# All 64 gate blocks in one stretch, with the gathered rows held back meanwhile

## The chip, the cores and the metric

The kernel runs on one core of a Trainium2 chip. The metric is the device time of one execution in microseconds (us); it was 2382.42 us before (median of three runs, 2381.3 to 2387.97). Everything is float32.

## The reference, cut to what matters

One layer of a hybrid block: four parallel mixers over 512 latent and 256 context tokens, an output projection, and then a PEER feed-forward stage, which is the only part that the change concerns:

```
def peer_ffn(f, wq, k1, k2, u_tab, v_tab):          # blocks of 128 tokens
        q = (fb @ wq).reshape(PEER_BLOCK, PEER_HEADS, 2, PEER_DK // 2)
        s1 = einsum('thd,kd->thk', q[:, :, 0], k1);  s2 = einsum('thd,kd->thk', q[:, :, 1], k2)
        v1, i1 = top_k(s1, 16);  v2, i2 = top_k(s2, 16)
        cand = v1[..., :, None] + v2[..., None, :];  cand_idx = i1[..., :, None] * N_KEYS + i2[..., None, :]
        top, pos = top_k(cand, 16);  idx = take_along_axis(cand_idx, pos)
        gate = softmax(top)
        act = gelu(einsum('thkd,td->thk', u_tab[idx], fb)) * gate
        return einsum('thk,thkd->td', act, v_tab[idx])
```

There are 512 tokens, 8 heads with 16 chosen experts each (128 pairs for a token), and 16384 experts, each with one row of 1024 numbers in `peer_u` and one in `peer_v`. After it come a gated residual and a last RMSNorm.

## The kernel before, in words

The PEER stage treats its 512 tokens in two ways at once.

**Gathered half (tokens 0 to 255).** For each pair number p % 128 of token tile p // 128, GpSimd fetches by an indirect DMA one row of `peer_u` for each of the 128 tokens (512 KB), VectorE multiplies it with the token's features and sums (`dot_product`, L1799 to L1802), ScalarE applies GELU to 16 such dots at a time (`gathered_dots`, L1181 to L1184), GpSimd fetches the rows of `peer_v` in the same manner, and VectorE adds them with their weights (`accumulate`, L1804 to L1815). All fetches, 512 of 512 KB each, are issued on GpSimd's queue in the order of their use (L1248 to L1263) into five buffers: a fetch waits until the row five before it has been used (`row_used`). The `peer_v` rows run LAG = 24 steps behind the `peer_u` rows, so that between them one row of each kind is used in turn.

**Dense half (tokens 256 to 511).** TensorE computes the dots of these 256 tokens with all 16384 experts (`expert_dots`, 64 calls, the "dense dots"), with `peer_u` streamed by SyncE into a ring of three 512 KB buffers. ScalarE's GELU writes them to `gS`. Then 64 **gate blocks** of four tokens each set the gate: VectorE makes the one-hot matrix O1 of the first key times the gate weight (L1783 to L1787, four instructions of 128x128 for a block), ScalarE makes the one-hot matrix O2 of the second key (`distances`, four instructions at L1197, and `one_hot_e2`, one at L1201), TensorE multiplies the two (`gate_block`, four products of 128x128x128, recorded at L348 as eight instructions), and VectorE multiplies the result from PSUM into `gS` (L1789 to L1792). O1, O2, `away` and the PSUM bank have two buffers each. Last come the **V rows**: `expert_sum` streams `peer_v` through the same ring of three buffers on SyncE's queue and adds 128 blocks of 128 experts into four PSUM banks, four products of 128x512 for a block (eight recorded instructions).

**Order of ScalarE in the gate stretch.** `distances(n)` waits for the end of TensorE's block n - 2, since it overwrites that block's buffers. ScalarE's loop issues `distances(n + 1)` ahead of `one_hot_e2(n)`:

```
            for n in range(NBLK):
                if n + 1 < NBLK:
                    distances(n + 1)
                    a.all_but(BLK_T)
...
                one_hot_e2(n)
```

**Order of TensorE.** 64 `expert_dots`, then the two transposes of the chosen indices (`ix0`, `ix1`), 64 `gate_block`, a wait until VectorE has read the last two gate blocks, 128 `expert_sum`. One queue, no other work between.

**Order of VectorE.** One loop over p (L1846 to L1858), written out by hand: in each step a gathered dot, some steps of the routing (top-k) of the later token tiles, from p = 104 on two steps of the generator `dense_gates` (a step builds O1 for block n and multiplies in block n - 1; 65 steps, so 33 turns of the loop), and one gathered sum. The generator's first step waits at L1778 until ScalarE has read the last dense dots. After the loop VectorE does the final sums and norms (`final_sum`, `final_row`).

**SyncE's queue** holds the ring loads in order; a load waits until TensorE has released its buffer, and the first three V blocks are loaded during the gate stretch. In the middle of the V rows it also loads some tiles for the end (`last_rows`, L896 to L901).

Of the kernel before, what the change touches and what calls it, by code (L numbers as in the profile page):

```python
# [15 lines left out]
ALU = mybir.AluOpType  # L16
# [3 lines left out]
P = 128  # L20
# [16 lines left out]
BLK_T = 4  # L37
# [2 lines left out]
ROWS_IN = 5  # L40
NROWS = 2 * P
LAG = 24
GATES_FROM, GATES_A_STEP = 104, 2
S_BANKS = 6

DOTS_AT = {9: 0, 20: 1, 31: 2, 41: 3, 51: 4, 61: 5}
EXPS_AT = {10: 1, 25: 2, 43: 3}
GATE_DOTS_AT = {20: 6, 52: 7}


COL_TILES = ([(128 * j, "a") for j in range(4)] + [(OFF_B + 128 * j, "u") for j in range(2)]
# [42 lines left out]
def build_program(nc, A, out):  # L94
    ctx = ExitStack()
    with ctx:
        sem_cache = {}

        def sem(name):
            if name not in sem_cache:  # L100
                sem_cache[name] = ctx.enter_context(nc.semaphore(name))
            return sem_cache[name]
# [8 lines left out]
        def at(kb, *shape):  # L111

            n = int(np.prod(shape))
            v = arena[:, int(kb * 256):int(kb * 256) + n]
            names = "abcd"[:len(shape)]
            if len(shape) == 1:
                return v
            return v.rearrange(f"p ({' '.join(names)}) -> p {' '.join(names)}",
                               **{k: s for k, s in zip(names, shape)})

        def bank(b, *shape):
            n = int(np.prod(shape)) if shape else 512
            v = psum[:, b * 512:b * 512 + n]
            if len(shape) < 2:
                return v
            names = "abcd"[:len(shape)]
            return v.rearrange(f"p ({' '.join(names)}) -> p {' '.join(names)}",
                               **{k: s for k, s in zip(names, shape)})
# [125 lines left out]
        O1 = [at(192 + 2 * i, BLK_T, P) for i in range(2)]  # L254
        away = [at(196 + 2 * i, BLK_T, P) for i in range(2)]
        idxT = [at(0.5 + 1.5 * a, 3, P) for a in range(2)]
# [19 lines left out]
        def own(name, shape, dt=F32):  # L276
            return ctx.enter_context(nc.sbuf_tensor(name, shape, dt))

        iota16 = own("iota16", [P, 16])
        iota128 = own("iota128", [P, P])  # L280
# [42 lines left out]
        def full(e, name):  # L323

            b, k = use_of[name]
            e.wait_ge(bank_full[b], k)
            return b
# [4 lines left out]
        def row_of_u(p):  # L332

            return p if p < LAG else 2 * p - LAG
# [574 lines left out]
        def _(e):  # L909
            a = Engine(e, "act")  # L910
# [32 lines left out]
            for g in range(NTILE):  # L943
                c = 1 if g < NCTX else 0
# [69 lines left out]
            for j, (_, part) in enumerate(COL_TILES):  # L1014
# [5 lines left out]
                elif part in "zv":  # L1020
                    t = (j - 6) if part == "v" else (j - 14)
# [159 lines left out]
            def gathered_dots(n):  # L1181
                e.wait_ge(sem("row_used"), row_of_u(16 * n + 15) + 1)
                x = dots[:, n % 3, :]
                act(x, x, ACT.Gelu_apprx_tanh).then_inc(sem("dots_ready"), 1)  # L1184
# [7 lines left out]
            def distances(n):  # L1192
                t = n * BLK_T % P
                if n >= 2:
                    full(e, f"blend{n - 2}")
                for c in range(BLK_T):
                    a.do(act(away[n % 2][:, c, :], iota128[:, :], ACT.Abs, scale=-1.0,  # L1197
                             bias=idxT[n * BLK_T // P][:, 1, t + c:t + c + 1]))

            def one_hot_e2(n):  # L1200
                act(O2[n % 2].rearrange("p t j -> p (t j)"), away[n % 2].rearrange("p t j -> p (t j)"), ACT.Relu,  # L1201
                    scale=-1.0, bias=one_c).then_inc(sem("o2_ready"), 1)
# [20 lines left out]
# [4 lines that stand above are left out]
                else:  # L1227
                    a.sync()
                one_hot_e2(n)
                if n in GATE_DOTS_AT:  # L1230
                    gathered_dots(GATE_DOTS_AT[n])
            for n in range(8, 16):
                gathered_dots(n)
            for i in range(NLAT):
                e.wait_ge(sem("fin_sum"), i + 1)
# [31 lines left out]
        def _(e):  # L1267
            v = Engine(e, "dve")

            def free(b):  # L1270
                e.sem_inc(bank_free[b], 1)

            def signal(name):
                e.sem_inc(sem(name), 1)  # L1274

            tt, ts, stt, cp = e.tensor_tensor, e.tensor_scalar, e.scalar_tensor_tensor, e.tensor_copy
# [3 lines left out]
            def bc(ap, shape):  # L1280
                return ap.to_broadcast(shape)
# [488 lines left out]
            def dense_gates():  # L1770

                for a in range(2):
                    b = full(e, f"ix{a}")
                    v.step(cp(idxT[a].rearrange("p s t -> p (s t)"), bank(b)[:, 0:3 * P]))  # L1774
                    free(b)
                    signal("idxT")
                for m in range(HALF - S_BANKS, HALF):
                    e.wait_ge(bank_free[use_of[f"S{m}"][0]], owed_at[f"S{m}"])  # L1778
                for n in range(NBLK + 1):
                    if n < NBLK:  # L1780
                        if n >= 2:
                            full(e, f"blend{n - 2}")
                        for t in range(BLK_T):  # L1783
                            a, c = divmod(n * BLK_T + t, P)
                            last = ts(O1[n % 2][:, t, :], iota128[:, :], idxT[a][:, 0, c:c + 1], idxT[a][:, 2, c:c + 1],  # L1785
                                      ALU.is_equal, ALU.mult)
                        last.then_inc(sem("o1_ready"), 1)  # L1787
                    if n:
                        b = full(e, f"blend{n - 1}")  # L1789
                        x = gS2[:, :, :, (n - 1) * BLK_T:n * BLK_T]  # L1790
                        tt(x, x, bank(b, BLK_T, P).rearrange("p t (h j) -> p h j t", h=2), ALU.mult)\  # L1791
                            .then_inc(bank_free[b], 1)  # L1792
                    yield
# [5 lines left out]
            def dot_product(p):  # L1799
                x = row_landed(row_of_u(p))  # L1800
                e.tensor_tensor_reduce(x, x, f_tok[p // P], 1.0, 0.0, ALU.mult, ALU.add,  # L1801
                                       dots[:, p // 16 % 3, p % 16:p % 16 + 1]).then_inc(sem("row_used"), 1)  # L1802

            def accumulate(p):  # L1804
                n = p // 16
                if p % 16 == 0:
                    e.wait_ge(sem("dots_ready"), n + 1)
                    v.step(tt(dots[:, n % 3, :], dots[:, n % 3, :], gw[:, p // P, p % P:p % P + 16], ALU.mult))
                x = row_landed(row_of_v(p))
                w, acc = dots[:, n % 3, p % 16:p % 16 + 1], accS[p // P]  # L1810
                if p % P == 0:
                    ts(acc, x, w, None, ALU.mult).then_inc(sem("row_used"), 1)
                else:
                    e.wait_ge(sem("row_used"), row_of_v(p - 1) + 1)
                    stt(acc, x, w, acc, ALU.mult, ALU.add).then_inc(sem("row_used"), 1)  # L1815

            def final_sum(i):
                if i < 2:
                    e.wait_ge(sem("row_used"), row_of_v(P * i + P - 1) + 1)
                    v.step(tt(accS[i], accS[i], gate2, ALU.mult))  # L1820
                else:
                    for c in range(2):
                        b = full(e, f"acc{2 * (i - 2) + c}")
                        v.step(tt(accS[i][:, c * 512:(c + 1) * 512], bank(b), gate2[:, c * 512:(c + 1) * 512], ALU.mult))
                        free(b)
                v.step(tt(accS[i], accS[i], hfin[i], ALU.add))
                v.step(e.tensor_tensor_reduce(fsq, accS[i], accS[i], 1.0, 0.0, ALU.mult, ALU.add, stat[:, i:i + 1]))
                signal("fin_sum")
# [11 lines left out]
            def other_routes():  # L1840
                for i in range(1, NLAT):
                    e.wait_ge(sem("s_ready"), 4 * (i + 1))
                    yield from route(i)

            routes, gates = other_routes(), dense_gates()
            for p in range(NROWS + LAG):  # L1846
                if p < NROWS:
                    dot_product(p)
                for _ in range(8 if p < LAG else 6):
                    next(routes, None)  # L1850
                if p >= GATES_FROM:
                    for _ in range(GATES_A_STEP):
                        next(gates, None)
                if p >= LAG:
                    accumulate(p - LAG)
                if p == NROWS - 8:
                    e.wait_ge(sem("last_rows"), 16 * 6)
                    final_sum(0)  # L1858
# [76 lines left out]
```

## Time and profile before

| | us |
|---|---|
| median of three runs | 2382.42 |
| the profiled execution, its own time | 2387.76 |
| its span, first to last instruction | 2386.0 |
| TensorE busy in the span | 1969.1 |
| VectorE busy in the span | 1424.3 |
| ScalarE busy in the span | 407.4 |
| GpSimd busy in the span | 596.4 |
| bytes moved by DMA | 478.45 MB |

The profile is of one execution. "Granted clock" is TensorE's clock as a share of 2.4 GHz. A row of the timeline gives a start, a length, the engine, the line and in brackets how long the engine stood idle before it and which event is taken to have ended that. For an instruction with several waits the event named is the one that came last by the records. The DMA share is the mean busy share of the core's 16 DMA engines. The buffers of the kernel lie in one tensor, so nearly every tile is called `arena`: go by lines.

### The profile page before, as it was taken

The numbers are of one execution on the slowest core, as the hardware profiler recorded it, in microseconds if no ns is written. First come the engines' busy times: TensorE is split into PE (matmuls) and PEld (weight loads), VectorE is DVE, ScalarE is ACT, GpSimd is POOL, SyncE is SP. The second block draws the span as 40 slices with busy tenths as digits, with TensorE's granted clock in tenths as the row PEclk, the third lists the DMA queues.
The fourth block names the chain that finished last, engine by engine and source line by source line (L and its number), as shares of the span: only waits on it lengthen the run. The fifth ranks groups of instructions, "written<-read, shape, count | busy, mean of one in ns | idle before, by whom it ended". The sixth has DMA issues, their size and how long they took to land.

```text
span 2386.0 us, 22688 instructions
## 1 busy us (share of the span) xinstructions
PE 1969.1 (83%) x8228; PEld 1328.5 (56%) x8228; DVE 1424.3 (60%) x2731; ACT 407.4 (17%) x827; POOL 596.4 (25%) x518
## 2 busy tenths in 40 slices
PE   6799899658888889999999999955455999979980
PEld 2368563147777776446888888744444444434430
DVE  2453645564444441288599976667767566656677
ACT  1301313321111122111101010024443000000000
POOL 0000000000000000003144536543323645645453
PEclk9898999879999989999999999965555999999995
DMA  9111004310000015007598989963444999999996
GB/s 366 45 53 45 27 18 177 106 45 1 1 1 1 1 41 216 27 0 239 207 349 336 392 297 408 399 254 123 133 131 141 392 409 406 406 409 403 409 386 219
DMA packets 126816, 478.45 MB, mean 201 GB/s; under 512 B 14304, under 2 KB 15200, under 8 KB 123632
## 3 DMA queue, kind: packets, MB, share of 16 engines
q0 software_dynamic: 73728, 268.47, 30.1%
q1 hardware_dynamic: 52976, 208.52, 22.9%
q8 instruction: 66, 1.08, 0.2%
q14 instruction: 46, 0.38, 0.0%
HBM read 470.63 MB, written 6.31 MB: 200 GB/s over the span
## 4 chain that ended last, share of the span: by engine, by line
PE 42%; DMA 25%; DVE 19%; issue 6%; POOL 4%; ACT 3%; SPq 0%; DVEq 0%; ACTq 0%
PE psum L348 41%; DMA arena<-in_peer_v,idxG 10%; DMA arena<-in_peer_u,idxG 9%; POOL arena L1251 4%; DMA arena<-in_peer_ut 3%; DVE arena L1815 3%; DVE arena L1785 3%; DVE arena L1801 2%; DVE arena L1380 1%; DVE arena L1591 1%; DVE arena L1791 1%; DMA arena<-in_pos 1%; DVE arena L1593 1%; ACT arena L949 1%; DVE arena L1563 1%
## 5 line engine op out<-in xcount | busy, mean ns | idle before, releaser
L348 PE MATMUL psum<-arena 128*128 128x128 f32 (+6 forms) x8010 | 1940.1, 408 | 332.9 <-DVEq L1274 73.7
L348 PEld LDWEIGHTS psum<-arena 128*128 128x128 f32 (+2 forms) x8010 | 1302.2, 203 | 963.2 <-issue 579.2
L1251 POOL DMA_INDIRECT arena<-in_peer_u,idxG x256 | 317.9, 1242 | 1579.6 <-ACTq L917 1079.1
L1815 DVE SCALAR_TENSOR_TENSOR arena<-arena 128x1024 f32<-128x1024 f32 x254 | 325.8, 1283 | 130.7 <-DMA arena<-in_peer_v,idxG 121.1
L1801 DVE CUSTOM_DVE_ANT_0 arena<-arena 128x1024 f32<-128x1024 f32 x256 | 313.1, 1223 | 124.9 <-DMA arena<-in_peer_u,idxG 124.6
L1251 POOL DMA_INDIRECT arena<-in_peer_v,idxG x256 | 278.0, 1086 | 180.3 <-DVE arena L1801 133.8
L1591 DVE COPY_PREDICATED arena<-levels,psum 128x512 f32<-128x512 uint8 x60 | 43.9, 731 | 123.2 <-PE psum L348 123.2
L1189 ACT ACTIVATE arena<-psum 128x512 f32<-128x512 f32 x64 | 38.2, 597 | 411.0 <-PE psum L348 411.0
L1197 ACT ACTIVATE arena<-iota,arena 128x128 f32<-128x128 f32 x256 | 81.7, 390 | 145.2 <-PE psum L348 135.2
L1791 DVE TENSOR_TENSOR arena<-arena,psum 128x512 f32<-128x512 f32 x64 | 44.0, 687 | 75.9 <-PE psum L348 75.4
L1184 ACT ACTIVATE arena<-arena 128x16 f32<-128x16 f32 x16 | 3.4, 211 | 484.4 <-DVE arena L1801 484.4
L1126 ACT ACTIVATE arena<-psum 128x512 f32<-128x512 f32 x72 | 43.0, 597 | 215.1 <-PE psum L348 215.1
L1785 DVE TENSOR_SCALAR arena<-iota,arena 128x128 f32<-128x128 f32 x256 | 71.3, 365 | 0.5 <-DVE arena L1774 0.5
L1593 DVE COPY_PREDICATED arena<-levels,psum 128x512 f32<-128x512 uint8 x72 | 51.5, 715 | 16.7 <-PE psum L348 16.7
L1201 ACT ACTIVATE arena<-arena 128x512 f32<-128x512 f32 x64 | 45.1, 706 | 0.0
L351 PE MATMUL psum<-arena 128*128 128x128 f32 x218 | 32.2, 295 | 13.9 <-DVEq L1274 7.3
L1358 DVE SCALAR_TENSOR_TENSOR arena<-arena 128x512 f32<-128x512 f32 x60 | 39.8, 750 | 0.0
L351 PEld LDWEIGHTS psum<-arena 128*128 128x128 f32 x218 | 26.5, 151 | 23.2 <-DVEq L1274 9.9
L1363 DVE TENSOR_TENSOR arena<-psum,arena 128x48 f32<-128x48 f32 x1 | 0.2, 207 | 65.4 <-PE psum L348 65.4
L1755 DVE TENSOR_REDUCE arena<-arena 128x8 f32<-128x128 f32 x4 | 1.1, 286 | 52.2 <-ACTq L917 52.2
L1676 DVE MAX8 v<-arena 128x8 f32<-128x128 f32 x64 | 14.3, 280 | 29.1 <-ACTq L917 28.7
L1172 ACT ACTIVATE arena<-psum 128x512 f32<-128x512 f32 x16 | 9.6, 597 | 108.6 <-PE psum L348 108.6
(210 smaller groups left out, 797.6 us busy)
## 6 DMA issues: line engine op xcount, KB each, us to landing
arena<-in_peer_ut SPq DMA_DIRECT2D x128, 512.0 KB, 6.4
arena<-in_peer_v SPq DMA_DIRECT2D x128, 512.0 KB, 6.7
arena<-in_ada_w SPq DMA_DIRECT2D x16, 1024.0 KB, 5.3
arena<-in_w_in SPq DMA_DIRECT2D x25, 512.0 KB, 3.2
arena<-in_ada_w SPq DMA_DIRECT2D x4, 2048.0 KB, 13.5
arena<-in_wqT SPq DMA_DIRECT2D x16, 512.0 KB, 4.2
h_scratch<-arena SPq DMA_DIRECT2D x8, 512.0 KB, 6.3
arena<-in_peer_u,idxG POOLq DMA_INDIRECT x256, 8.0
```

The lines of the kernel that those rows point to most:

```text
L348: return pe.matmul(o, l, r, start=start, stop=stop, **k)
L351: return pe.transpose(o, i, mat(IDENT))
L1126: a.step(act(Ri[d].rearrange("p a b c -> p (a b c)"), bank(b), ACT.Copy))
L1197: a.do(act(away[n % 2][:, c, :], iota128[:, :], ACT.Abs, scale=-1.0, bias=idxT[n * BLK_T // P][:, 1, t + c:t + c + 1]))
L1201: act(O2[n % 2].rearrange("p t j -> p (t j)"), away[n % 2].rearrange("p t j -> p (t j)"), ACT.Relu, scale=-1.0, bias=one_c).then_inc(sem(" ...
L1251: e.indirect_dma_start(rows_in[row % ROWS_IN], None, table, bass.IndirectOffsetOnAxis(ap=idxG[:, tile, c:c + 1], axis=0))\
L1591: v.do(e.copy_predicated(q4(Xi[d]), bc(levels[:, lx, :].unsqueeze(1), [P, 4, P]), bank(b1, 4, P)))
L1593: v.do(e.copy_predicated(q4(Yi[d]), bc(levels[:, ly, :].unsqueeze(1), [P, 4, P]), bank(b2, 4, P)))
L1785: last = ts(O1[n % 2][:, t, :], iota128[:, :], idxT[a][:, 0, c:c + 1], idxT[a][:, 2, c:c + 1], ALU.is_equal, ALU.mult)
L1791: tt(x, x, bank(b, BLK_T, P).rearrange("p t (h j) -> p h j t", h=2), ALU.mult)\
L1801: e.tensor_tensor_reduce(x, x, f_tok[p // P], 1.0, 0.0, ALU.mult, ALU.add, dots[:, p // 16 % 3, p % 16:p % 16 + 1]).then_inc(sem("row_used ...
L1815: stt(acc, x, w, acc, ALU.mult, ALU.add).then_inc(sem("row_used"), 1)
```

## The change

The gate blocks are no longer spread over 33 turns of VectorE's loop. When p reaches 104, VectorE runs the whole generator at once, 65 steps with no gathered dot and no gathered sum between. The gathered work of those turns comes after the last gate block. O1 of a block is now made by two instructions of 128x512 (compare, then multiply by the gate weight, with a wait between), in place of four of 128x128 that do both. On ScalarE the GELUs of gathered dots 6 and 7 move from behind blocks 20 and 52 to behind the last block. The first gate block still waits for the same events as before, ScalarE's instructions for O2 and TensorE's order are the same, and so are SyncE's and GpSimd's.

```
-GATES_FROM, GATES_A_STEP = 104, 2
+GATES_FROM = 104
-GATE_DOTS_AT = {20: 6, 52: 7}
...
                 one_hot_e2(n)
-                if n in GATE_DOTS_AT:
-                    gathered_dots(GATE_DOTS_AT[n])
-            for n in range(8, 16):
+            for n in range(6, 16):
                 gathered_dots(n)
...
-                        for t in range(BLK_T):
-                            a, c = divmod(n * BLK_T + t, P)
-                            last = ts(O1[n % 2][:, t, :], iota128[:, :], idxT[a][:, 0, c:c + 1], idxT[a][:, 2, c:c + 1],
-                                      ALU.is_equal, ALU.mult)
-                        last.then_inc(sem("o1_ready"), 1)
+                        a, c = divmod(n * BLK_T, P)
+                        shape, x = [P, BLK_T, P], O1[n % 2]
+                        v.do(tt(x, bc(iota128[:, :].unsqueeze(1), shape),
+                                bc(idxT[a][:, 0, c:c + BLK_T].unsqueeze(2), shape), ALU.is_equal))
+                        v.sync()
+                        tt(x, x, bc(idxT[a][:, 2, c:c + BLK_T].unsqueeze(2), shape), ALU.mult)\
+                            .then_inc(sem("o1_ready"), 1)
...
-                if p >= GATES_FROM:
-                    for _ in range(GATES_A_STEP):
-                        next(gates, None)
+                if p == GATES_FROM:
+                    for _ in gates:
+                        pass
```

## Rows read from the trace of the kernel before

**Rows 1.** Page: TensorE's granted clock in 40 slices of 59.65 us

```profile
PEclk9898999879999989999999999965555999999995
```

**Rows 2.** Windows: gate stretch, V rows, and after them; busy time (instructions)

```profile
core 0: us, PE busy (x) PEld busy (x) DVE busy (x) ACT busy (x) POOL busy (x), PEclk, DMA share, GB/s
1580.00:1841.00 261.00, 130.72 (x513) 114.02 (x513) 184.98 (x420) 120.49 (x321) 81.41 (x64) 0.50 0.40 129
1841.00:2315.00 474.00, 453.42 (x1023) 190.37 (x1024) 296.69 (x360) 1.51 (x7) 259.44 (x235) 0.98 1.02 402
2315.00:2364.00 49.00, 0.81 (x2) 0.00 (x0) 38.87 (x35) 1.79 (x3) 31.34 (x26) 0.56 0.84 302
```

**Rows 3.** Timeline: one and a half blocks out of the gate stretch

```profile
1643.67 2.05 PE L348 MATMUL psum<-arena 128*128 128x128 f32 x8 [2.03 <-issue]
...
1645.76 1.28 ACT L1197 ACTIVATE arena<-iota,arena 128x128 f32<-128x128 f32 x4 [2.18 <-PE psum L348]
...
1646.94 0.71 ACT L1201 ACTIVATE arena<-arena 128x512 f32<-128x512 f32 x1
...
1647.74 2.05 PE L348 MATMUL psum<-arena 128*128 128x128 f32 x8 [2.03 <-DVE arena L1785]
1649.83 1.28 ACT L1197 ACTIVATE arena<-iota,arena 128x128 f32<-128x128 f32 x4 [2.18 <-PE psum L348]
```

**Rows 4.** Waits in the gate stretch, 1577 to 1841

```profile
ACT arena L1197 <- PE psum L348: 135.2, 62, 2.2
...
PE psum L348 <- DVE arena L1785: 60.8, 30, 2.0
```

**Rows 5.** Timeline: first and last gate block, and what follows

```profile
1582.57 2.05 PE L348 MATMUL psum<-arena 128*128 128x128 f32 x8 [13.13 <-ACT arena L1201]
...
1835.13 3.75 PE L348 MATMUL psum<-arena 128*128 128x128 f32 x16 [2.03 <-DVE arena L1785]
...
1840.94 13.43 PE L348 MATMUL psum<-arena 128*128 128x512 f32 x24 [2.06 <-issue]
1840.96 1.28 DVE L1815 SCALAR_TENSOR_TENSOR arena<-arena 128x1024 f32<-128x1024 f32 x1
```

**Rows 6.** Line L1801 (gathered dots) in windows; each two records

```profile
1580.00:1841.00 261.00, 39.28 (x64) 0.50 0.40 129
1841.00:2315.00 474.00, 143.22 (x232) 0.98 1.02 402
2315.00:2364.00 49.00, 3.70 (x6) 0.56 0.84 302
```

**Rows 7.** Line L1815 (gathered sums) in windows; each one record

```profile
1580.00:1841.00 261.00, 40.96 (x33) 0.50 0.40 129
1841.00:2315.00 474.00, 149.12 (x116) 0.98 1.02 402
2315.00:2364.00 49.00, 34.76 (x27) 0.56 0.84 302
```

**Rows 8.** Line L1745 (broadcast compare) and L1791 (from PSUM): lengths

```profile
L1745 DVE TENSOR_TENSOR arena<-arena,iota x16: 1224/1225/1226, 1054.5 to 1406.2; 128x1024 f32<-128x1024 f32 x16
...
L1791 DVE TENSOR_TENSOR arena<-arena,psum x64: 681/687/690, 1584.7 to 1840.2; 128x512 f32<-128x512 f32 x64
```

**Rows 9.** DMA issues, V rows (1841 to 2315): median us to landing

```profile
arena<-in_peer_v,idxG POOLq DMA_INDIRECT x117, 8.5
```

**Rows 10.** DMA issues, after them (2315 to 2386): the same

```profile
arena<-in_peer_v,idxG POOLq DMA_INDIRECT x25, 6.1
```

**Rows 11.** All engines in one window of the end

```profile
2329.50:2354.40 24.90, 0.00 (x0) 0.00 (x0) 19.74 (x17) 0.00 (x0) 18.30 (x16) 0.50 0.89 319
```

**Rows 12.** Timeline of the end: the last gathered sums

```profile
2360.89 2.67 DVE L1815 SCALAR_TENSOR_TENSOR arena<-arena 128x1024 f32<-128x1024 f32 x2 [0.37 <-DMA arena<-in_peer_v,idxG]
```

**Rows 13.** Waits in the V rows, 1881 to 2315

```profile
PE psum L348 <- DMA arena<-in_peer_v: 19.4, 11, 13.5
```

## The prediction

> **What bounds the kernel now.** I read the page first for where TensorE's clock falls: it is at half level, 1.2 GHz, for some 260 us late in the run [rows 1]. Then windows cut at the borders of the stages [rows 2]. There are three stretches to see. In the gate stretch (1580 to 1841) no engine is near full: TensorE 130.7 of 261 us, VectorE 185, ScalarE 120.5, DMA share 0.40. So a chain of waits sets its length. In the V rows (1841 to 2315) the DMA share is 1.02 at 402 GB/s and TensorE is busy 453 of 474 us: DMA is full, and TensorE nearly. After the V rows (2315 to 2364) TensorE is done, and what is left is gathered rows.
>
> The chain of the gate stretch has to be read from the timeline [rows 3], since two views of the waits contradict each other: TensorE's waits are put down to VectorE's O1 (60.8 us), while ScalarE's L1197 waits 62 times, 135.2 us, for TensorE [rows 4]. In the timeline TensorE's block ends at 1643.67 + 2.05 = 1645.72. ScalarE starts `distances` at 1645.76 (four instructions, 1.28 us), `one_hot_e2` at 1646.94, as the last of them drains (0.71 us, done at 1647.65), and TensorE's next block starts at 1647.74. By the code that is a closed loop: `distances(n + 1)` needs the end of block n - 1, `one_hot_e2(n)` stands behind it on ScalarE, and block n needs it. VectorE's O1 ends at about the same moment in every second block, and it is named only because it came last; in the other blocks the wait is as long (2.03 us both times) with O1 done before. So a block costs 2.05 + 2.02 = 4.07 us on TensorE and ScalarE in turn. The stretch confirms it: from the first block at 1582.57 to the 63rd at 1835.13 [rows 5] are 62 periods, 252.56 / 62 = 4.07 us, with no spread, although VectorE has a gathered dot and sum in only every second of them.
>
> **The change, part by part.**
>
> *Gate blocks in one burst.* VectorE no longer has a dot (1.23 us with its accumulator read: 39.28 us for 32 [rows 6]) and a sum (40.96 / 33 = 1.24 us [rows 7]) between two pairs of blocks. It wasn't in the loop above, so the period stays 4.07 us. I cost the gain at 0, but for the very end: the last multiplication from PSUM stands behind a sum and a dot there. The last block ends at 1835.13 + 3.75 = 1838.88 and the V rows begin at 1840.94, 2.06 us later [rows 5]; with nothing before it the multiplication takes 0.69 us [rows 8]. **-1.3 us**.
>
> *O1 in two instructions.* No row shows this instruction. The nearest is a broadcast compare of 128x1024 at 1.225 us, and half of its size gives 0.61 us; 128x512 with a PSUM operand takes 0.69 us [rows 8]. Two are 1.2 to 1.4 us. With the 0.69 us of the multiplication VectorE has 1.9 to 2.1 us of work in a period of 4.07. Cost 0. The cover is gone only from about 3.3 us for O1 on: each 0.1 us beyond would cost 6.4 us. The waiting instruction (the multiply behind its compare) has nothing of another kind queued behind it in the burst.
>
> *GELUs 6 and 7 moved behind block 63.* Two instructions of 0.2 us on ScalarE, which is idle after the gates. Those who wait are the sums from p = 120 on, after the burst. Cost 0.
>
> *The queues.* SyncE's queue is at the same point in both kernels: three V blocks loaded, the fourth waiting for TensorE. GpSimd issues nothing new; its next fetch waits with five rows landed, and nothing else is queued behind it. ScalarE has only its gate work.
>
> *The gathered rows held back.* This is the cost. In the stretch VectorE does 32 dots (64 records of two each [rows 6]) and 32 sums ahead of the one that starts at 1840.96 [rows 5, 7]. After the change it stands at the same place of the program 32 turns earlier: 64 rows of 512 KB, 33.6 MB, are still to be fetched and used. Can the V stretch take them? It uses 116 dots and 116 sums in 474 us [rows 6, 7], 232 rows, 2.04 us a row, with DMA full. TensorE waits only 19.4 us there for its rows of V [rows 13], so the V rows go at their own pace and gathered rows get what is left. Both stay as they are, so the V rows end where they did and the 64 rows lie behind them, alone. The price of a row there: from below DMA at the V stretch's full rate, 0.524 MB / 402 GB/s = 1.30 us [rows 2]; from above the 2.04 us of the V stretch. The nearest row is the end itself, where rows are fetched with no ring load beside them: 319 GB/s [rows 11], 0.524 / 0.319 = **1.64 us**. A fetch lands in 6.1 us there and in 8.5 beside the V rows [rows 9, 10]; five buffers go round in 8.2 and 10.2 us, so both paces are the round of the five buffers and not VectorE's 1.24. I take 1.64: 64 x 1.64 = **+105.0 us**.
>
> The Trainium skill ("DMA: Bandwidth & Descriptors", section "Where 436 GB/s comes from") puts the ceiling of the 16 engines at 435 GB/s; if the held rows ran at it, they would cost 77 us and the run would come to some 2458 us, an estimate by that page. Here no stretch of the gathered rows alone comes near it: the end shows 319 GB/s.
>
> **Sum:** 105.0 - 1.3 = +103.7 us, on the profiled execution 2387.76 + 103.7 = 2491.5. That execution stands 5.3 us above the median; on the median it is 2382.42 + 103.7 = **2486 us**.
>
> **The rivals.**
>
> *A. The wait for O1 is real, and the burst breaks it (faster).* For it: the waits view names L1785 in 30 of TensorE's waits [rows 4], and VectorE is the busiest engine of the stretch [rows 2]. Then freed of dots and sums the period would fall to the longest engine alone: TensorE 2.05, VectorE about 2.0, ScalarE 1.28 + 0.71 = 1.99. At 2.05 the burst is 64 x 2.02 = 129 us shorter: 2486 - 129 = 2357 us. It decides at one place, whether `distances(n + 1)` can begin before block n - 1 ends; by the price, the change becomes faster once the period falls below 4.07 - 103.7 / 64 = 2.45 us. Against it: 62 of ScalarE's instructions wait for TensorE [rows 4], each starts 0.04 us after the block's end [rows 3], and the diff leaves ScalarE's order alone. 4%.
>
> *B. TensorE's clock rises in the burst.* A block is 2.05 us at the granted 0.50. At full speed it would take half, so 64 x 1.02 = 65 us less: 2421 us. Against it: the clock was at 0.50 through the stretch with TensorE busy 130.7 of 261 us [rows 2], and the burst gives it the same blocks at the same period. 4%.
>
> *C. The held rows are hidden in the V rows.* The V stretch would have to use 296 rows in 474 us, 1.60 us each. That needs 190.5 + 33.6 = 224 MB through DMA in it, where 402 x 474 = 190.5 MB pass now at a share of 1.02 [rows 2]. It would give 2382 us, no change. Against it is just that share. 2%.
>
> *D. It doesn't do what it says:* two instructions of O1 longer than 3.3 us, or a tail pace as slow as in the V stretch. The latter gives 64 x 2.04 = 131 us: 2512 us. It is in the range. Beyond it 3%.
>
> **How the numbers follow.** The forecast has 87%: 2486 us. Its unknown is the price of a row, 1.30 to 2.04 us: 2382.4 + 83.2 - 1.3 = 2464 and 2512 us. That is the range; A, B, C and what lies beyond D, 13% together, are left out. About 0.3% (7 us) is what a measurement of this kernel can tell from no change. Faster by more: A, 4%. Within: C and what falls between, 3%. Slower: 93%.
>
> **What would show it.** In the profile after: gate blocks still every 4.07 us from about 1582 to 1839 at clock 0.50, with no L1801 and no L1815 between them and DMA near 0; V rows from about 1839.6 to 2314 with DMA full; then some 93 gathered rows in place of 29 behind them, at about 1.6 us each, and VectorE's last sum about 104 us later than now (2360.89 + 2.67 = 2363.6 [rows 12]). Wrong would be: gate blocks at a period near 2 or 3 us (A, B), V rows that last longer than 474 us, since the rows held back take their bandwidth, or a pace of the rows behind them far from 1.64.

## The result, and the profile after

The changed kernel takes 2491.3 us (median of four, 2487.9 to 2496.51), the kernel before 2384.64 in the same comparison: ratio 1.0449, 95% interval 1.0424 to 1.0475. The change makes it 4.5% slower, by 106.7 us; the forecast was +103.7 us, 2486 us, in a range of 2464 to 2512. The profiled execution has a span of 2489.2 us (before 2386.0).

Windows of the kernel after, cut at the borders of its stages (gate stretch, V rows, gathered rows behind them), which answer to [rows 2]:

```profile
core 0: us, PE busy (x) PEld busy (x) DVE busy (x) ACT busy (x) POOL busy (x), PEclk, DMA share, GB/s
1575.00:1835.00 260.00, 130.62 (x513) 113.96 (x513) 126.98 (x194) 120.57 (x320) 0.00 (x0) 0.50 0.01 4
1835.00:2311.00 476.00, 452.20 (x1024) 190.60 (x1024) 297.27 (x362) 1.51 (x7) 237.61 (x235) 0.98 1.01 401
2311.00:2467.00 156.00, 0.12 (x1) 0.00 (x0) 118.63 (x132) 2.23 (x5) 116.09 (x88) 0.52 0.87 299
```

Three things are to be seen. VectorE's busy time in the gate stretch has fallen from 185 to 127 us, but TensorE and ScalarE have the same busy time in the same length at the same clock: VectorE did not set that stretch. DMA is idle in it (share 0.01, before 0.40). And the third stretch, 49 us before, is 156 us long, at 299 GB/s.

The timeline of the kernel after, two gate blocks in the burst, which answers to [rows 3]:

```profile
1579.92 0.69 DVE L1790 TENSOR_TENSOR arena<-arena,psum 128x512 f32<-128x512 f32 x1 [2.16 <-PE psum L347]
1579.92 1.28 ACT L1196 ACTIVATE arena<-iota,arena 128x128 f32<-128x128 f32 x4 [2.18 <-PE psum L347]
1580.52 0.69 DVE L1782 TENSOR_TENSOR arena<-iota,arena 128x512 f32<-128x512 f32 x1
1581.10 0.71 ACT L1200 ACTIVATE arena<-arena 128x512 f32<-128x512 f32 x1
1581.24 0.69 DVE L1785 TENSOR_TENSOR arena<-arena 128x512 f32<-128x512 f32 x1
...
1581.91 2.05 PE L347 MATMUL psum<-arena 128*128 128x128 f32 x8 [2.03 <-issue]
1583.99 0.69 DVE L1790 TENSOR_TENSOR arena<-arena,psum 128x512 f32<-128x512 f32 x1 [2.06 <-PE psum L347]
```

From the end of one block (1579.88) to the next's start TensorE waits 2.03 us, while ScalarE makes `distances` and `one_hot_e2` (1579.92 to 1581.81). VectorE has finished its three instructions and waits for TensorE as well (2.06 us). The waits of the kernel after in the gate stretch say it in sums:

```profile
ACT arena L1196 <- PE psum L347: 135.3, 62, 2.2
DVE arena L1790 <- PE psum L347: 130.8, 64, 2.2
...
PE psum L347 <- DVE arena L1785: 12.5, 1, 12.5
```

ScalarE's wait is what it was, 135.3 us 62 times (135.2 in [rows 4]). TensorE's 30 waits "for VectorE's O1" are gone from the view (one is left, the start), and TensorE is not faster by anything: they were names, not causes. A row of the kernel before shows it for the block of [rows 3] that starts at 1647.74, where the view names O1:

```profile
1646.36 1.11 DVE L1785 TENSOR_SCALAR arena<-iota,arena 128x128 f32<-128x128 f32 x4
```

O1 of that block ends at 1647.47, and ScalarE's `one_hot_e2` at 1646.94 + 0.71 = 1647.65, 0.18 us later.

Cut at the events themselves (first gate block, first V product, end of the V products, end of the last gathered sum), the executions compare as follows. Rows are gathered rows used by VectorE in each stretch; each dot is counted as one.

| profile | gate stretch us | rows | V rows us | rows | behind them us | rows | rest us | span us |
|---|---|---|---|---|---|---|---|---|
| before | 258.4 | 64 | 474.9 | 232 | 47.8 | 30 | 22.4 | 2386.0 |
| after | 257.1 | 0 | 476.1 | 236 | 155.7 | 91 | 22.4 | 2489.2 |
| e1, O1's form alone | 258.4 | 64 | 473.4 | 233 | 49.4 | 30 | 22.4 | 2382.3 |
| e2, burst alone | 257.1 | 0 | 476.1 | 234 | 156.1 | 92 | 22.4 | 2487.4 |
| e3, four steps a turn | 258.4 | 32 | 477.3 | 232 | 106.1 | 62 | 22.4 | 2448.3 |
| e4, three steps in two turns | 257.6 | 85 | 478.4 | 236 | 9.9 | 7 | 22.4 | 2346.3 |
| e5, burst, loop opened | 123.9 | 0 | 472.6 | 232 | 159.5 | 95 | 22.4 | 2353.4 |
| e6, before, loop opened | 193.1 | 64 | 478.5 | 236 | 44.1 | 27 | 22.4 | 2315.7 |
| e7, e4 and loop opened | 217.4 | 85 | 477.0 | 234 | 13.1 | 9 | 22.4 | 2310.4 |
| e8, after, four row buffers | 257.1 | 0 | 476.7 | 212 | 221.9 | 115 | 22.4 | 2569.2 |
| e9, e7, late loads apart | 217.5 | 85 | 471.0 | 229 | 21.8 | 14 | 22.4 | 2309.6 |

(The first gate block starts at 1574.9 to 1591.0 us in these executions; the rest of the span is in the stretches.) From before to after: gates -1.3, V rows +1.2, behind them +107.9, and a start 4.7 us earlier (1577.83 for 1582.57), together +103.1 of the spans' +103.2 us.

### The profile page after: what moved, and what is told of

Read it like the earlier page. It is cut to its first block and busy times, and to the rows that moved or that the text cites. A ratio compares the mean times of both kernels' runs of the same rounds, so it can differ in the third digit from the quotient of the medians.

```text
span 2489.2 us, 22560 instructions
## 1 busy us (share of the span) xinstructions
PE 1965.6 (79%) x8228; PEld 1326.4 (53%) x8228; DVE 1446.6 (58%) x2603; ACT 407.4 (16%) x827; POOL 567.6 (23%) x518
## 5 line engine op out<-in xcount | busy, mean ns | idle before, releaser
L1248 POOL DMA_INDIRECT arena<-in_peer_u,idxG x256 | 292.3, 1142 | 1695.1 <-ACTq L916 1074.2
L1196 ACT ACTIVATE arena<-iota,arena 128x128 f32<-128x128 f32 x256 | 81.7, 390 | 144.7 <-PE psum L347 135.3
L1188 ACT ACTIVATE arena<-psum 128x512 f32<-128x512 f32 x64 | 38.2, 597 | 410.2 <-PE psum L347 410.2
L1125 ACT ACTIVATE arena<-psum 128x512 f32<-128x512 f32 x72 | 43.0, 597 | 216.5 <-PE psum L347 216.5
L1785 DVE TENSOR_TENSOR arena<-arena 128x512 f32<-128x512 f32 x64 | 44.3, 692 | 2.2
L1782 DVE TENSOR_TENSOR arena<-iota,arena 128x512 f32<-128x512 f32 x64 | 43.8, 684 | 0.5 <-DVE arena L1771 0.5
```

The source lines that it names most:

```text
L1248: e.indirect_dma_start(rows_in[row % ROWS_IN], None, table, bass.IndirectOffsetOnAxis(ap=idxG[:, tile, c:c + 1], axis=0))\
L1782: v.do(tt(x, bc(iota128[:, :].unsqueeze(1), shape), bc(idxT[a][:, 0, c:c + BLK_T].unsqueeze(2), shape), ALU.is_equal))
L1785: tt(x, x, bc(idxT[a][:, 2, c:c + BLK_T].unsqueeze(2), shape), ALU.mult)\
```

## The experiments

Theory 1: a gate block's period is set by TensorE and ScalarE taking turns, so a burst on VectorE wins nothing, and each gathered row held back costs its pace behind the V rows. Theory 2: VectorE's O1 is in the loop. Theory 3: the burst itself costs, not the number of rows.

**e1, O1's form alone.** The kernel before with the new O1:

```
-                        for t in range(BLK_T):
-                            a, c = divmod(n * BLK_T + t, P)
-                            last = ts(O1[n % 2][:, t, :], iota128[:, :], idxT[a][:, 0, c:c + 1], idxT[a][:, 2, c:c + 1],
-                                      ALU.is_equal, ALU.mult)
-                        last.then_inc(sem("o1_ready"), 1)
+                        a, c = divmod(n * BLK_T, P)
+                        shape, x = [P, BLK_T, P], O1[n % 2]
+                        v.do(tt(x, bc(iota128[:, :].unsqueeze(1), shape),
+                                bc(idxT[a][:, 0, c:c + BLK_T].unsqueeze(2), shape), ALU.is_equal))
+                        v.sync()
+                        tt(x, x, bc(idxT[a][:, 2, c:c + BLK_T].unsqueeze(2), shape), ALU.mult)\
+                            .then_inc(sem("o1_ready"), 1)
```

> The kernel before with one part of the change: O1 by two instructions of 128x512, gate blocks still spread over 33 turns. Theory 1 (a gate block's period is set by TensorE and ScalarE in turn, VectorE's O1 lies beside them): period still 4.07 us, time within 0.3% of before. Theory 2 (O1 on VectorE is in the loop): O1 costs 1.38 in place of 1.11 to 1.35 us, so up to 64 x 0.27 = 17 us slower.

Measured: 2384.5 us, ratio 1.0007 (0.9991 to 1.0023). Gate stretch 258.4 us as before. The form of O1 costs nothing, though its two instructions take 0.69 us each. Theory 2 loses its first leg.

**e2, the burst alone.** The kernel after with the old O1: the edit of e1 taken back. Of the change there stay the moved GELUs and

```
-                if p >= GATES_FROM:
-                    for _ in range(GATES_A_STEP):
-                        next(gates, None)
+                if p == GATES_FROM:
+                    for _ in gates:
+                        pass
```

> The changed kernel with the old O1 (four instructions of 128x128): the burst alone. Theory 1: period 4.07 us, as slow as the changed kernel, +104 to +108 us over before. Theory 2: faster than the changed kernel by up to 17 us.

Measured: 2489.22 us, ratio 1.0456 (1.0427 to 1.0485), +107 us. The whole loss comes with the burst, and the form of O1 has no part in it.

**e3, half of the rows held back.**

```
-GATES_FROM, GATES_A_STEP = 104, 2
+GATES_FROM, GATES_A_STEP = 104, 4
-GATE_DOTS_AT = {20: 6, 52: 7}
+GATE_DOTS_AT = {32: 6}
...
-            for n in range(8, 16):
+            for n in range(7, 16):
```

> The kernel before with four gate steps a turn in place of two: 16 turns lie in the gate stretch in place of 32, so 32 rows are held back in place of 64. Theory 1 (each row held back costs its pace behind the V rows, 1.64 to 1.7 us): +52 to +55 us, half of the change, gate period 4.07 us. Theory 3 (what costs is the burst as such, an idle DMA that starts anew or a stage that is late, not the number of rows): near 0 or near the full +105.

Measured: 2447.33 us, ratio 1.0269 (1.0243 to 1.0295), +65 us, 10 us more than expected. The stretch is again 258.4 us, and 62 rows lie behind the V rows in place of 30. The windows of e3 (gate stretch, V rows, behind them):

```profile
1584.00:1842.50 258.50, 130.61 (x512) 113.89 (x512) 145.22 (x362) 117.99 (x313) 40.71 (x31) 0.50 0.19 61
1842.50:2319.80 477.30, 452.30 (x1024) 189.69 (x1024) 294.31 (x358) 1.51 (x7) 249.81 (x234) 0.99 1.02 400
2319.80:2426.00 106.20, 0.01 (x1) 0.00 (x0) 81.14 (x88) 2.01 (x4) 78.88 (x58) 0.51 0.85 292
```

Of the spans' +62.3 us, 2.4 lie in the V rows and 1.6 in a later start. The 32 rows cost 58.3 us behind the V rows (106.1 - 47.8), 1.8 us each; the next 29 rows of the kernel after cost 49.6 us (155.7 - 106.1), 1.7 each. So the price is per row, and theory 3 falls: half of the rows cost a bit over half. A part of the first step has a name: the three instructions of the first token tile's final sum, at p = 248, stood in the V rows in the kernel before (2298 us, V rows until 2315.8) and stand behind them in the kernels with rows held back (2398 us in the profile after). They take some 3.8 us of VectorE. That leaves 54.5 us, 1.70 a row as an average; the rows ahead of the final sum go faster, as shown further below.

**e4, more rows in the stretch.** The kernel before with three gate steps in two turns:

```
-GATE_DOTS_AT = {20: 6, 52: 7}
+GATE_DOTS_AT = {16: 6, 42: 7}
...
-                    for _ in range(GATES_A_STEP):
+                    for _ in range(GATES_A_STEP - p % 2):
```

> The kernel before with three gate steps in two turns in place of four: 43 turns in the gate stretch, so 22 rows more than before are used there. VectorE then has about 11.2 us of work in three periods of 4.07 = 12.2 us. Theory 1: stretch still 261 to 265 us, 22 rows fewer behind the V rows, 22 x 1.65 = 36 us less, -32 to -36 us. Theory 2 (dots and sums lengthen the gate blocks): the stretch grows by 11 x 2.5 = 27 us, -9 us in all.

Measured: 2348.36 us, ratio 0.9861 (0.9838 to 0.9883), -34 us. VectorE is busy 206 of 257.7 us now:

```profile
1578.00:1835.70 257.70, 131.05 (x513) 114.06 (x513) 206.22 (x442) 118.13 (x314) 109.91 (x84) 0.50 0.53 170
```

11 more turns of gathered work lie in the gate stretch and it is no longer. This is the change in the other direction, and it is faster than both kernels, than the one before by 1.4%.

**e5, the loop opened, with the burst.** The kernel after, with ScalarE's wait for TensorE put where TensorE's buffer is written:

```
             def distances(n):
                 t = n * BLK_T % P
                 if n >= 2:
-                    full(e, f"blend{n - 2}")
+                    e.wait_ge(sem("o2_ready"), n - 1)
...
             def one_hot_e2(n):
+                if n >= 2:
+                    full(e, f"blend{n - 2}")
```

> The changed kernel with ScalarE's wait for TensorE moved from distances(n) to one_hot_e2(n), where the buffer that TensorE reads is written; distances(n) waits for one_hot_e2(n - 2) alone. This opens the loop between ScalarE and TensorE. Theory 1 (that loop set the 4.07 us): the period falls to the longest engine alone, 2.0 to 2.2 us, the gate stretch to 130 to 140 us in place of 257, no more rows are used in it, so 117 to 127 us less than the changed kernel, about 2370, 0.3 to 0.9% below the kernel before. Theory 2 (TensorE waited for VectorE's O1): period stays 4.07, 2491 us.

Measured: 2358.57 us, ratio to before 0.9891 (0.9876 to 0.9907). The gate stretch falls from 257.1 to 123.9 us, more than expected, and the rows behind the V rows are nearly as many as after the change (95 for 91). Timeline and window of e5:

```profile
1642.81 0.68 DVE L1792 TENSOR_TENSOR arena<-arena,psum 128x512 f32<-128x512 f32 x1
1642.95 0.97 PEld L347 LDWEIGHTS psum<-arena 128*128 128x128 f32 x8 [0.96 <-DVE arena L1787]
1642.95 1.16 PE L347 MATMUL psum<-arena 128*128 128x128 f32 x8 [0.77 <-DVE arena L1787]
1643.37 0.70 ACT L1202 ACTIVATE arena<-arena 128x512 f32<-128x512 f32 x1
1643.41 0.68 DVE L1784 TENSOR_TENSOR arena<-iota,arena 128x512 f32<-128x512 f32 x1
1644.11 1.28 ACT L1196 ACTIVATE arena<-iota,arena 128x128 f32<-128x128 f32 x4
1644.13 0.69 DVE L1787 TENSOR_TENSOR arena<-arena 128x512 f32<-128x512 f32 x1
1644.74 0.68 DVE L1792 TENSOR_TENSOR arena<-arena,psum 128x512 f32<-128x512 f32 x1
```

```profile
1575.00:1698.80 123.80, 76.58 (x512) 64.41 (x512) 118.74 (x189) 117.83 (x311) 0.00 (x0) 0.97 0.01 3
```

A block comes every 1.93 us (L1792 at 1642.81 and 1644.74), VectorE and ScalarE work nearly without a gap (118.7 and 117.8 of 123.8 us), and TensorE, with a granted clock of 0.97 in the mean, takes 1.16 us for a block. Here TensorE's waits do end with VectorE's O1, since VectorE now sets the pace together with ScalarE. The first blocks of e5 part the loop from the clock:

```profile
1574.92 3.97 PE L347 MATMUL psum<-arena 128*128 128x128 f32 x16 [12.94 <-DVE arena L1787]
1579.07 3.19 PE L347 MATMUL psum<-arena 128*128 128x128 f32 x16 [0.19 <-DVE arena L1787]
1583.25 1.16 PE L347 MATMUL psum<-arena 128*128 128x128 f32 x8 [0.99 <-DVE arena L1787]
```

The first two take 3.97 us together, as long each as at half clock before, and follow each other without a gap, where a block of the kernel before stands 4.07 us behind the last. So in these two blocks the opened order alone, before the clock rises, halves the period: the loop that theory 1 names set the 4.07 us.

**e6, the loop opened in the kernel before.** The edit of e5, on the kernel before:

```
-                    full(e, f"blend{n - 2}")
+                    e.wait_ge(sem("o2_ready"), n - 1)
...
             def one_hot_e2(n):
+                if n >= 2:
+                    full(e, f"blend{n - 2}")
```

> The kernel before with the same opening of the loop. VectorE has 5.7 us of work a turn of two blocks (185 us in 32.5 turns), so it now sets the stretch. Theory 1: 5.7 to 6.2 us a turn in place of 8.15, stretch about 185 to 202 us in place of 258, the same 64 rows used in it: 57 to 73 us less, about 2318. Theory 2: no change, 2382.

Measured: 2316.88 us, ratio 0.971 (0.9692 to 0.9728), -70 us. Gate stretch 193.1 us, 5.9 us a turn, VectorE busy in 180 of it; the same 64 rows in it.

**e7, both.** The edits of e4 and of e6 together:

```
-GATE_DOTS_AT = {20: 6, 52: 7}
+GATE_DOTS_AT = {16: 6, 42: 7}
...
-                    full(e, f"blend{n - 2}")
+                    e.wait_ge(sem("o2_ready"), n - 1)
...
             def one_hot_e2(n):
+                if n >= 2:
+                    full(e, f"blend{n - 2}")
...
-                    for _ in range(GATES_A_STEP):
+                    for _ in range(GATES_A_STEP - p % 2):
```

> Loop opened as in the last one, and three gate steps in two turns. VectorE: 3 x 1.65 + 2 x 2.48 = 9.9 us for three blocks, stretch about 215 us, 86 rows used in it, 7 rows left behind the V rows. Theory 1: the sum of e4 (-34 us) and of 43 us less stretch, about 2305. Theory 2: as e4, 2348.

Measured: 2310.35 us, ratio 0.968 (0.9659 to 0.9702). The stretch is 217.4 us, close to what was expected, and the time 5 us above it. The gain over e6 is only 6.5 us: with VectorE as the bound, each row taken into the stretch lengthens it (24.3 us for 21 rows) by over three quarters of what it saves behind (31.0 us). Taking rows into the gates is free only while another loop sets them.

**e8, four row buffers.** The kernel after with one buffer fewer:

```
-ROWS_IN = 5
+ROWS_IN = 4
```

> The changed kernel with four row buffers in place of five. Behind the V rows, where rows are fetched alone at 1.71 us each: if the round of the buffers sets that pace (landing 6.0 us, use 1.25, fetch 1.1), it becomes 2.0 to 2.15 us a row, and the whole run is slower by over 100 us. If DMA's rate or the issue on GpSimd sets it, it stays at 1.71.

Measured: 2570.77 us, ratio 1.0774 (1.0751 to 1.0798), some 80 us slower than the kernel after where over 100 was expected. Windows of e8 (V rows, behind them):

```profile
1848.00:2324.80 476.80, 450.12 (x1024) 191.81 (x1024) 266.78 (x327) 1.51 (x7) 217.88 (x211) 0.98 0.99 375
2324.80:2546.80 222.00, 0.04 (x1) 0.00 (x0) 149.04 (x169) 2.22 (x5) 139.92 (x113) 0.51 0.81 269
```

Behind the V rows a row takes 221.9 / 115 = 1.93 us in place of 1.71. That is less than the 2.0 expected as least, so the pace follows the round of the buffers but not in full proportion: with fewer transfers in flight each lands sooner (5.5 us at the median, 6.0 with five). The V stretch keeps its 477 us even at 375 GB/s: fewer gathered rows beside the V rows don't make these faster, either. The DMA share is 0.99 there at 375 GB/s and 1.01 in the kernel after at 401: a share near 1 doesn't mean that no more bytes could pass.

**e9, the late loads taken apart.** e7 with the four 512 KB loads of the residual rows six V blocks apart:

```
+HFIN_AT = {128 + HALF + 22 + 6 * i: i for i in range(4)}
...
-                    for i in range(NLAT):
-                        ld(hfin[i], h2_dram[i * P:(i + 1) * P, :], "last_rows")
+                if n in HFIN_AT:
+                    i = HFIN_AT[n]
+                    ld(hfin[i], h2_dram[i * P:(i + 1) * P, :], "last_rows")
```

> e7 with the four loads of the residual rows (512 KB each) taken apart: one every six V blocks in place of four in a row in SyncE's queue, where TensorE waits 13 to 14 us for its next V block in every kernel so far. If the V rows' 477 us are TensorE's own pace plus that wait, the stretch becomes 462 to 468 us, and with few gathered rows behind it the run is 7 to 12 us below e7, about 2300. If DMA's rate sets the V rows, the bytes are the same and nothing is won: 2310.

Measured: 2311.98 us, ratio to before 0.9697 (0.9681 to 0.9714), no faster than e7. The wait of 13.3 us is gone (TensorE's longest for a V block is 3.1 us) and the V rows take 471.0 us in place of 477.0, but 14 gathered rows are left behind them in place of 9, and these take 21.8 us in place of 13.1. The expectation failed. Both kernels move 400 GB/s in the V stretch, and it fits that what TensorE lost in waits the gathered rows had used; that is argued from the sums and not shown.

## Why the prediction was right, and which terms were off

**The gate stretch.** Forecast: period 4.07 us unchanged, gain 0 but for 1.3 us at the end. Measured: 258.4 to 257.1 us, -1.3. e1 to e4 leave it at 257 to 258 us with anything from 0 to 43 turns of gathered work in it, and e5 shows the loop by opening it. One reason in the prediction doesn't hold as it stands: O1 was not named because it came last. Where the rows show both, ScalarE's `one_hot_e2` ends 0.18 us after it. The reading that VectorE isn't in the loop stands without that reason, on the period.

**O1 in two instructions.** Forecast 1.2 to 1.4 us for both, hidden. Measured 0.69 and 0.69, at the upper end, hidden (e1).

**Moved GELUs and the queues.** Forecast 0. GELU 6 runs at 1859.8 us in the kernel after, once its last dot is made: ScalarE waits 28.9 us for it. No wait of VectorE for ScalarE shows in the V rows, and the rest of the span behind the last sum is 22.4 us in both kernels.

**The rows held back.** Forecast: 64 rows behind the V rows at 1.64 us, +105.0. Measured: 91 rows against 30, +107.9 us. The price of a row was right. In the kernel after, from the dot that starts at 2315.98 to the sum that starts at 2396.77, 49 rows are used with dots and sums in turn, 1.65 us each, at 318 GB/s (319 in [rows 11]):

```profile
2315.98:2396.77 80.79, 0.00 (x0) 0.00 (x0) 61.71 (x76) 0.22 (x1) 62.97 (x49) 0.50 0.91 318
```

The same count gives 1.66 us in e2 (50 rows) and 1.63 in e3 (19 rows). That the pace is the round of the five buffers, e8 bears out with four.

What was off are two other terms. Fewer than 64 rows moved, 61, since the V stretch used 236 rows in place of 232 (it begins with five rows landed, which may be why; that wasn't tried apart). And the prediction put nothing for the work that moves behind the V rows with the rows, the final sum of the first tile. It takes 3.8 us of VectorE, and the rows behind it go slower for a while: from the sum at 2396.77 the 21st row after it starts 40.2 us later, 5.5 us more than 21 x 1.65. The same count gives 3.9 us more in e2 and 4.8 in e3. So 61 x 1.65 = 100.7 us and some 4 to 5.5 for the final sum make 105 to 106 of the 107.9 us; the last 2 to 3 us have no cause shown. The two errors nearly cancel, and that part of the closeness of 105.0 is luck. The average of 1.71 us (155.7 / 91) is higher than 1.65 because the final sum is in it.

**The V rows.** Forecast: they end where they did. Measured: 476.1 for 474.9 us. The reason given, that TensorE goes at its own pace there, holds so far as e8 tests it (477 us at 375 GB/s), but e9 adds that its waits for V blocks aren't free time: with 6 us of them gone, the gathered rows behind took 9 us more. What sets the length of this stretch stays open.

**The rivals.** A (O1's wait is real) is refuted by the profile after and e1; its figure, 2357 us, is what e5 measures (2358.57) once ScalarE's order is changed, for its condition was just that `distances(n + 1)` can begin before block n - 1 ends. That the two figures are so near is partly luck: A took a period of 2.05 us and a burst 129 us shorter; e5 had 1.93 us and 133 us, and 3.8 us more behind the V rows than the kernel after. B: the clock stayed at 0.50 in the burst, as forecast. C (hidden in the V rows): the V stretch took in 4 rows more, not 64. The DMA share, which the prediction held against C, is by e8 no proof by itself. D (O1 longer, or a slower pace behind the V rows): O1 took 1.4 us, and the pace was 1.65 us.

## What to carry to other kernels

When two engines wait for each other, the view of waits can name a third one that ends at nearly the same moment, even 0.18 us sooner, as here. Read the ends of all that the waiting instruction needs in the timeline. Compare periods: if they don't move where the third engine has more work or less, it isn't in the loop, and its idle time there is room for other work (e4), not a reason to clear it (the change). And work held back from a stretch with idle DMA costs its full pace later, at the point where nothing runs beside it; price it by the rows of that stretch, and look what other work moves along with it (here a final sum).

## What the runs showed of the hardware that was not expected

The clock followed the opened loop. With TensorE busy 130.6 of 260 us in the kernel after it was granted 0.50 (1.2 GHz); in e5, with 76.6 of 123.8 us busy in the same 64 blocks, 0.97 in the mean: 0.62 until 1583.2 us, while TensorE worked through its first four blocks with one gap of 0.19 us, and 1.00 from there on. That matches the rule of the Trainium skill ("TensorE: Matmul & The Clock Gate", section "What's actually happening") that activity releases the throttle. A block went from 2.05 to 1.16 us, a little more than half. The two windows of e5:

```profile
1574.90:1583.20 8.30, 7.16 (x32) 6.40 (x32) 5.86 (x10) 8.17 (x23) 0.00 (x0) 0.62 0.09 36
1583.20:1698.80 115.60, 69.51 (x480) 58.11 (x480) 112.89 (x180) 109.76 (x290) 0.00 (x0) 1.00 0.00 1
```

In e6 and e7 the stretch was granted 0.63 and 0.66 in the mean; in e7 a block by itself mostly took 1.16 us and two in a row 3.78, nearly as long as the first two of e5. What the higher clock itself gives e5 wasn't tried apart: VectorE and ScalarE are full there, so a TensorE block of 2.05 us would have made the period about 2.05 in place of 1.93 at the least.
